# First attention of a two-block model: norm sums as rows of one bank, value units dealt between the heads, the meta corner as one softmax, and a split output product

## The diff under test

The sum of squares of each q/k unit now goes to its own two rows of one 32-row bank, through a shifted slice of a matrix that is zero but for two columns; the root and the inverse are then taken once for all sixteen units, and a product with a 0/1 matrix spreads each unit's rows over the partitions again. The output norm does the same with eight rows. The value units 2 to 7 are placed between the norm, the first logits and the heads. The meta tokens' own logits (16 by 16 in each of 16 head parts) leave the heads and become one softmax over one tile. ScalarE takes over the copies of the head outputs. The output product is split into high and low parts of weights and activations, three passes instead of one whole product. GpSimd builds the small matrices ahead of time; a few semaphores of an earlier stage are merged. Longer runs of removed lines are cut after their first line, since the listing above has them.

```diff
@@ -55,7 +55,7 @@
     ("ffn4_in", 44, 8, 44, 4), ("ffn4_out", 24, 8, 8, 4),
 ]
-IN_PARTS = {_name: {"mix_out": 0, "a_out": 0, "b_out": 0, "b_in": 4}.get(_name, _units) for _name, _units, *_ in PHASES}
+IN_PARTS = {_name: {"mix_out": 0, "b_out": 0, "b_in": 4}.get(_name, _units) for _name, _units, *_ in PHASES}
 UNIT0, OUT0, UNITS, SPLIT0 = {}, {}, {}, {}
 _u = _o = _v = 0
 for _name, _units, _m, _outs, _nb in PHASES:
...
@@ -498,12 +514,14 @@
                                             start=start and k == 0, stop=stop and k == KD - 1)
                 last.then_inc(unit_done, 1)
-            def split(units, b, bank_out, hi, lo, m=KD, k0=0, start=True, stop=True, normed_before=None):
+            def split(units, b, bank_out, hi, lo, m=KD, k0=0, start=True, stop=True, normed_before=None, heads_ready=False):
                 pe.wait_ge(split_done, units)
                 for k in range(m):
                     if normed_before is not None:
                         pe.wait_ge(hw_ready, normed_before + k + 1)
+                    if heads_ready:
+                        pe.wait_ge(o_ready, k + 1)
                     w = slice(k * P, (k + 1) * P)
                     nc.tensor.matmul(bank_out, w_hi[:, b, w], hi(k0 + k), start=start and k == 0, stop=False)
                     nc.tensor.matmul(bank_out, w_hi[:, b, w], lo(k0 + k), start=False, stop=False)
@@ -840,90 +858,171 @@
             ffn(1, 0)
+            def qk_square_sum(i):
+                pe.wait_ge(qk_sq, i + 1)
+                nc.tensor.matmul(ps[0:2 * HEADS, 5, 0:T], pair_mean[:, 2 * (HEADS - 1 - i):2 * (HEADS - 1 - i) + 2 * HEADS],
+                                 sq[:, i % 8, :], start=i == 0, stop=i == HEADS - 1).then_inc(head_stat, 1)
+            def v_unit(j):
+                if j < 2:
+                    pe.wait_ge(acc_free, OUT0["a_in"] + 12 + j + 1)
+                else:
+                    pe.wait_ge(v_copied, j - 1)
+                u = UNIT0["a_in"] + 16 + j
+                split(SPLIT0["a_in"] + 16 + j + 1, u % RING, acc_bank(j % 2, T), *normed(0))
+            def turn_v(j):
+                pe.wait_ge(acc_free, OUT0["a_in"] + 16 + j + 1)
+                for c, (t0, n) in enumerate(CHUNKS):
+                    last = nc.tensor.transpose(ps[0:n, j % 2, c * P:(c + 1) * P], v_a[:, j, t0:t0 + n], ident)
+                last.then_inc(v_turned, 1)
+            def spread_qk(i):
+                hd, part = i // 2, i % 2
+                if i >= 3:
+                    pe.wait_ge(qk_ready, i - 2)
+                row = 2 * (KD * part + hd)
+                rows = pair_rows[0:2 * HEADS, row:row + 2, :].rearrange("p a n -> p (a n)")
+                nc.tensor.matmul(ps[:, 5 + i % 3, 0:T], rows, qk_inv[0:2 * HEADS, 0, :],
+                                 start=True, stop=True).then_inc(head_spread, 1)
+            def a_logits(hd):
+                pe.wait_ge(qk_ready, 2 * hd + 2)
+                if hd >= 1:
+                    pe.wait_ge(soft_in, hd)
+                for c0, n, k0, k1 in ((0, TILE_1, META, TILE_1), (TILE_1, T, TILE_1, T)):
+                    for m in range(2):
+                        q, k = q_a[64 * m:64 * m + 64, hd, k0:k1], k_a[64 * m:64 * m + 64, hd, 0:n]
+                        last = nc.tensor.matmul(ps[:, 3 + m, c0:c0 + n], q, k, start=True, stop=True)
+                        if c0:
+                            last.then_inc(logits_mm, 1)
+            def meta_logits():
+                pe.wait_ge(lam_exp, 1)
+                for m in range(2):
+                    if m:
+                        pe.wait_ge(meta_half, 1)
+                    for hd in range(KD):
+                        i = KD * m + hd
+                        last = nc.tensor.matmul(ps[0:META, 2, i * META:(i + 1) * META], q_a[64 * m:64 * m + 64, hd, 0:META],
+                                                k_a[64 * m:64 * m + 64, hd, 0:META], start=True, stop=True)
+                    last.then_inc(meta_half if m == 0 else meta_mm, 1)
+            def turn_meta():
+                pe.wait_ge(meta_sums, 2)
+                for hd in range(KD):
+                    last = nc.tensor.transpose(ps[0:META, 2, hd * META:(hd + 1) * META], meta_w[0:META, hd, :], ident[0:META, 0:META])
+                last.then_inc(meta_mm, 1)
+            def meta_values():
+                pe.wait_ge(meta_moved, 2)
+                for hd in range(KD):
+                    last = nc.tensor.matmul(ps[:, 2, hd * META:(hd + 1) * META], v_tok[0:META, 0, hd * P:(hd + 1) * P],
+                                            meta_t[0:META, hd, :], start=True, stop=True)
+                last.then_inc(meta_mm, 1)
+            def turn_p(hd):
+                pe.wait_ge(p_ready, hd + 1)
+                if hd >= 1:
+                    pe.wait_ge(p_copied, 2 * hd)
+                w = soft[:, 2 * (hd % 2), :]
+                nc.tensor.transpose(ps[0:META, 5, 0:P], w[:, 0:META], ident)
+                nc.tensor.transpose(ps[0:META, 5, P:SEQ], w[:, TILE_1:TILE_1 + META], ident).then_inc(p_turned, 1)
+                nc.tensor.transpose(ps[:, 6, 0:P], w[:, META:TILE_1], ident)
+                nc.tensor.transpose(ps[:, 6, P:2 * P], w[:, TILE_1 + META:TILE_1 + META + P], ident)
+                nc.tensor.transpose(ps[:, 6, 2 * P:3 * P], w[:, TILE_1 + META + P:TILE_W], ident).then_inc(p_turned, 1)
+            def a_value(hd):
+                pe.wait_ge(p_copied, 2 * hd + 2)
+                pe.wait_ge(v_copied, hd + 1)
+                if hd >= 1:
+                    pe.wait_ge(o_copied, hd)
+                e = slice(hd * P, (hd + 1) * P)
+                o = ps[:, 7, 0:SEQ]
+                nc.tensor.matmul(o, v_tok[0:META, 0, e], p_t0[0:META, hd % 2, :], start=True, stop=False)
+                nc.tensor.matmul(o, v_tok[:, 1, e], p_t1[:, hd % 2, 0:SEQ], start=False, stop=False)
+                nc.tensor.matmul(o[:, P:SEQ], v_tok[:, 2, e], p_t1[:, hd % 2, SEQ:SEQ + P], start=False, stop=True).then_inc(o_mm, 1)
+            def o_square_sum(i):
+                pe.wait_ge(o_sq, i + 1)
+                if i == 0:
+                    pe.wait_ge(meta_moved, 3)
+                last = nc.tensor.matmul(ps[0:KD, 2, 0:T], head_mean[:, KD - 1 - i:2 * KD - 1 - i], sq[:, i, :],
+                                        start=i == 0, stop=i == KD - 1)
+                if i == KD - 1:
+                    last.then_inc(head_stat, 1)
             for e in range(16):
                 straight("a_in", e, normed(0), T, normed_before=None if e else 8 * (NORM["a"] - 1))
                 if e == 0:
                     summed_stats("a", 0)
-            for i in range(16):
...
+                    pe.wait_ge(means_made, 2)
+                else:
+                    qk_square_sum(e - 1)
+            v_unit(0)
+            qk_square_sum(15)
+            pe.wait_ge(acc_free, OUT0["a_in"] + 15)
             pe.wait_ge(lam_in, 1)
-            nc.tensor.matmul(ps[:, 7, 0:2], C("ones")[0:64, :], small[0:64, 0, 0:2], start=True, stop=True).then_inc(lam_mm, 1)
...
+            nc.tensor.matmul(ps[:, 2, 0:2], C("ones")[0:64, :], small[0:64, 0, 0:2], start=True, stop=True).then_inc(lam_mm, 1)
+            v_unit(1)
+            pe.wait_ge(head_inverse, 1)
+            for i in range(4):
+                spread_qk(i)
+            a_logits(0)
+            turn_v(0)
+            turn_v(1)
+            for i in range(4, 8):
+                spread_qk(i)
+            v_unit(2)
+            for i in range(8, 16):
+                spread_qk(i)
+            a_logits(1)
+            pe.wait_ge(qk_ready, 16)
+            meta_logits()
+            for hd in range(8):
+                if hd < 6:
+                    if hd >= 1:
+                        a_logits(hd + 1)
+                    if hd < 5:
+                        v_unit(hd + 3)
+                elif hd == 6:
+                    a_logits(7)
+                if hd == 4:
+                    turn_meta()
+                turn_p(hd)
+                if hd < 6:
+                    turn_v(hd + 2)
+                a_value(hd)
+                if hd == 5:
+                    pe.wait_ge(v_copied, 8)
+                    meta_values()
+                if hd == 6:
+                    for i in range(5):
+                        o_square_sum(i)
+            for i in range(5, KD):
+                o_square_sum(i)
+            pe.wait_ge(head_inverse, 2)
+            for i in range(KD):
                 if i >= 4:
-                    pe.wait_ge(soft_in, i - 3)
...
+                    pe.wait_ge(o_normed, i - 3)
+                nc.tensor.matmul(ps[:, 4 + i % 4, 0:T], ident[0:KD, i:i + 1].broadcast_to([KD, P]), o_inv[0:KD, 0, :],
+                                 start=True, stop=True).then_inc(head_spread, 1)
+            heads = (lambda k: o_hi[:, k, :], lambda k: o_lo[:, k, :])
             for e in range(KD):
                 bank_wait("a_out", e, 4)
                 u = UNIT0["a_out"] + e
```

(250 more changed lines are left out.)

164 lines of the change are left out of this document (18 added, 146 removed).

## The computation

```python
def _diff_attention(h, pos, cid, w_in, qk_norm, lam, subln, lambda_init, rel_bias):
    q, k, v = jnp.split(h @ w_in, [2 * A_HEADS * A_HD, 4 * A_HEADS * A_HD], axis=-1)
    q = _rms_norm(q.reshape(bsz, t, A_HEADS, 2, A_HD), qk_norm[0])
    k = _rms_norm(k.reshape(bsz, t, A_HEADS, 2, A_HD), qk_norm[1])
    v = v.reshape(bsz, t, A_HEADS, A_VD)
...
    def block(qb, qpos):
...
        logits = jnp.einsum("bqhmd,bkhmd->bmhqk", qb, k).astype(jnp.float32) * scale + bias
        visible = cid[None, :] <= _chunk_id(qpos)[:, None]
        p = jax.nn.softmax(jnp.where(visible, logits, NEG_INF), axis=-1)
        pd = p[:, 0] - lam_full * p[:, 1]
        return jnp.einsum("bhqk,bkhe->bqhe", pd.astype(v.dtype), v)
...
    o = _rms_norm(o, subln) * (1.0 - lambda_init)
    return o.reshape(bsz, t, A_HEADS * A_VD)

# in second_block, for each layer
    h = h + mix @ w_out[layer]
    h = h + 0.5 * _swiglu(_rms_norm(h, ln_ffn2[layer]), ffn2_wi[layer], ffn2_wo[layer])
```

## Baseline

| | before |
|---|---|
| median of the runs | 2472.04 us |
| time of the profiled execution | 2469.98 us |
| its span | 2468.1 us |
| PE busy | 2279.5 us (92%) |
| VectorE (DVE) busy | 1697.2 us (69%) |
| ScalarE (ACT) busy | 1141.6 us (46%) |
| mean granted TensorE clock | 0.95 |
| PE / DVE busy, 1444 to 1462 us | 12.52 / 16.96 us |
| PE / DVE busy, 1462 to 1485 us | 11.57 / 21.12 us |
| PE / DVE busy, 1580 to 1594.7 us | 6.22 / 14.44 us |

### Profiler output for the unedited kernel

The page is one execution under the profiler, slowest core; times in us unless marked ns, Lnnn a source line. Parts: engine busy times, 40 slices in busy tenths (PEclk is TensorE's granted clock), DMA queues, the critical chain, the costliest instruction groups (busy, mean ns, idle before and its releaser), DMA issues.

```text
span 2468.1 us, 42892 instructions
## 1 busy us (share of the span) xinstructions
PE 2279.5 (92%) x15408; PEld 2078.7 (84%) x15408; DVE 1697.2 (69%) x3067; ACT 1141.6 (46%) x1631; POOL 247.1 (10%) x153
## 2 busy tenths in 40 slices
PE   6988899999988999999899978799999998778999
PEld 5987799999977788888799966489999996457999
DVE  6799569999759655555886674557666765844774
ACT  4432257777768555555444433334343342233443
POOL 4751100000027000000110000010010010001000
PEclk8998999999989999999899986599999999989999
DMA  4432455656560566666555531045565562202555
GB/s 133 149 96 86 129 163 186 187 182 185 186 198 0 153 188 187 187 187 188 176 172 178 180 102 52 9 145 170 177 181 177 170 189 77 67 1 85 182 184 179
DMA packets 107969, 359.46 MB, mean 146 GB/s; under 512 B 12992, under 2 KB 21568, under 8 KB 107760
## 3 DMA queue, kind: packets, MB, share of 16 engines
q1 hardware_dynamic: 105792, 354.04, 46.5%
q10 hardware_dynamic: 2096, 4.36, 0.5%
HBM read 356.22 MB, written 6.46 MB: 147 GB/s over the span
## 4 chain that ended last, share of the span: by engine, by line
PE 80%; DVE 13%; issue 2%; ACT 2%; POOL 1%; DMA 1%; SPq 0%; DVEq 0%; POOLq 0%; ACTq 0%
PE ps L508 18%; PE ps L510 18%; PE ps L509 18%; PE ps L809 14%; DVE ps L1220 2%; PE ps L497 2%; DVE hot_keys L1457 1%; DVE big L1567 1%; PE ps L1035 1%; PE ps L734 1%; POOL sq L2140 1%; DVE big L1700 1%; PE ps L788 1%; DVE big L1639 1%; PE ps L974 1%
## 5 line engine op out<-in xcount | busy, mean ns | idle before, releaser
L508 PE MATMUL ps<-hw_hi,w_hi 128*128 128x272 f32 (+1 forms) x3104 | 897.6, 289 | 41.6 <-DVE ring_lo L405 12.2
L510 PE MATMUL ps<-hw_hi,ring_lo 128*128 128x272 f32 (+1 forms) x3104 | 892.1, 287 | 0.0
L509 PE MATMUL ps<-hw_lo,w_hi 128*128 128x272 f32 (+1 forms) x3104 | 890.8, 287 | 0.0
L399 ACT ACTIVATE w_hi<-ring 128x1024 fp32r<-128x1024 f32 x612 | 646.3, 1057 | 526.5 <-DMA ring<-in_ffn_in_dram 200.6
L405 DVE TENSOR_TENSOR ring_lo<-ring,w_hi 128x1024 fp32r<-128x1024 f32 x572 | 712.0, 1246 | 212.2 <-ACT w_hi L399 208.6
L508 PEld LDWEIGHTS ps<-hw_hi,w_hi 128*128 128x128 f32 x3104 | 593.1, 191 | 48.7 <-issue 38.9
L510 PEld LDWEIGHTS ps<-hw_hi,ring_lo 128*128 128x128 f32 x3104 | 593.1, 191 | 0.0
L509 PEld LDWEIGHTS ps<-hw_lo,w_hi 128*128 128x128 f32 x3104 | 591.8, 191 | 0.6
L809 PE MATMUL ps<-w_hi,hid_parts 128*128 128x512 f32 x1024 | 279.7, 395 | 2.3 <-DVE hid_parts L1484 2.3
L809 PEld LDWEIGHTS ps<-w_hi,hid_parts 128*128 128x128 f32 x1024 | 192.8, 188 | 47.5 <-issue 2.5
L508 PE MATMUL ps<-gated_hi,w_hi 128*128 128x272 f32 (+1 forms) x704 | 201.7, 287 | 3.6 <-DVE big L1527 3.6
(11 more groups left out here) (355 smaller groups left out, 2531.4 us busy)
## 6 DMA issues: line engine op xcount, KB each, us to landing
ring<-in_ffn_in_dram SPq DMA_DIRECT2D x176, 512.0 KB, 3.5
ring<-in_down_dram SPq DMA_DIRECT2D x128, 512.0 KB, 3.5
ring<-in_up_dram SPq DMA_DIRECT2D x128, 512.0 KB, 3.5
ring<-in_ffn_out_dram SPq DMA_DIRECT2D x96, 512.0 KB, 3.6
ring<-in_a_in_dram SPq DMA_DIRECT2D x24, 512.0 KB, 3.5
ring<-in_xbc_dram SPq DMA_DIRECT2D x16, 512.0 KB, 3.6
ring<-in_conf_dram SPq DMA_DIRECT2D x16, 512.0 KB, 3.5
ring<-in_mix_out_dram SPq DMA_DIRECT2D x16, 512.0 KB, 3.5
```

The costliest lines, as they stand in the source:

```text
L399: nc.scalar.activation(w_hi[:, u % RING, :], ring[:, u % RING, :], ACT.Copy).then_inc(hi_done, 1)
L508: nc.tensor.matmul(bank_out, w_hi[:, b, w], hi(k0 + k), start=start and k == 0, stop=False)
L509: nc.tensor.matmul(bank_out, w_hi[:, b, w], lo(k0 + k), start=False, stop=False)
L510: last = nc.tensor.matmul(bank_out, ring_lo[:, b, w], hi(k0 + k), start=False, stop=stop and k == m - 1)
```

## Timing with the edit

Run time stayed within half a per cent, down by 0.34%.

| | before | after |
|---|---|---|
| median of the runs | 2471.9 us | 2465.13 us |
| ratio to before | | 0.9966, 95% interval 0.9957 to 0.9976 |
| profiled execution / its span | 2469.98 / 2468.1 us | 2459.27 / 2457.4 us |
| mean granted TensorE clock | 0.95 | 0.957 |
| VectorE busy | 1697.2 us | 1666.1 us |

The kernel is 7 to 8 us faster, a third of a per cent; 16 us was forecast. The kernel before was run again beside the changed one, and one execution of each (4470.81 and 3735.79 us) stood far off the others and is left out of the ratio. The stages, each with a view of both traces. The first fence has stretches of the kernel before, cut at the last q/k unit, the first logits, the last value product, the first and the last output unit; the columns are those of the earlier trace rows.

A forecast was written before the change was run, and what follows sets the result against it. No single engine was taken to bound the stretch, which passes between VectorE and a PE-VectorE-PE chain per head. Saved 23, 9 and 8 us, added 21 and 3: net about 16, so 2456 us, range 2438 to 2471.

The forecast's parts named there:

- The inversions off the path: Between q/k units and first head: one inversion of 1.8 us replaces sixteen; the stretch falls from 62 to 39 us, saving 23.
- The norm of the outputs: VectorE stretch for the eight outputs, 1576.2 to 1594.7: one inversion, then scalings and low parts, about 9 us, 9 fewer.
- The price of a sum: Sixteen sums and sixteen spreads, each two TensorE records of 0.255 us: 16 us added, half in the q/k stage.
- The head: Each of eight attention heads goes from 8.34 to about 11 us, 21 us more over eight.
- the meta corner: The meta tokens' own part, taken as its own piece: 3 us more, counted beside the 21 for the heads.
- The rival of a slow head: At TensorE's low clock a head with its value unit takes 14 us, 24 more in all: 2480 us; no separate chance.
- Dealing the value units: Five value units, about 16 us of work, move from ahead of the heads to between them.
- The output product: Split into 24 records of 0.129 us a unit instead of 16 of 0.255: 4.1 to 3.1 us, 8 over eight units.

## Afterwards

### Why the prediction was right, and which of its steps missed

The time, 2465.13 us, lies in the range of 2438 to 2471 us, and the direction was right. The gain was about half of the forecast: 7 us instead of 16. That the total stayed in the range is in part luck, as several misses went against each other. The main cause of the outcome is that the change gains about 43 us outside the eight attention heads and gives 34 of them back inside them, where 24 had been expected. Most of those 34 come of one place in the program's order: VectorE's low part of a weight unit was put ahead of the end of the head's softmax. With nothing but these two swapped, so that the softmax ends first, the heads took 28.9 us less and the kernel 2434.33 us, 31 us less than the changed kernel and 1.5% less than the kernel before.

**The inversions off the path: right.** The prediction took sixteen inversions and scalings as VectorE's chain ahead of the heads, with one inversion left, and 23 us saved from there to the heads. The traces have 22.8, though two of its terms missed by 4 us each and cancelled, as told below. When the sixteen inversions were put back, fifteen of them useless, the kernel took 29 us more, about their own 15 times 1.85 us. The trick works because an inversion takes 1.83 us for 32 rows of 272 columns and 1.84 for 8 rows, as long as one for 128 rows did: sums laid in rows share the instruction. The Trainium skill, "VectorE: DVE Perf Modes", section "First, the fixed hardware budget", describes the reciprocal as an iterative divide in the engine's pipe. In this trace it takes 1.83 us where a scaling of as many columns takes 0.50; the trace shows the length alone, not how the engine divides.

**The norm of the outputs: right.** Forecast 9 us, measured 11.7 between the last value product and the output product. Five of the eight sums now stand ahead of the last head, though, inside the stretch of the heads, so not all of the 11.7 is gained. With the old norm put back there, sums and all, the kernel took 7.7 us more, and its trace was 11.4 us longer from one norm's statistics to the next.

**The price of a sum: too low.** The prediction gave each of the sixteen sums 0.51 us, two records at 0.255 us. Between two split units one costs 0.76 us: unit and sum repeat every 3.79 us, a unit alone every 3.03. The q/k stage grew by 12 us and not by 8; the stretch behind it came out 4 us shorter than forecast, 26.9 and not 31, which by luck hid the miss in the total. With the sums in two runs of eight they took 0.48 us each and the kernel 2459.5 us, though with an interval that overlaps that of the changed kernel.

**The head: the step that failed.** The prediction said 11 us a head, because low parts join VectorE's chain and the value product is no longer hidden. It is 13.1 to 13.9 us in heads 1 to 6 and 12.1 on average with the shorter first and last; the corner apart, the eight heads took 97 us and not 88. Counted was the low part's own 1.2 us: a head with neither unit nor parts took 9.7 us when the value units had been put ahead of the heads, and 9.7 and 1.2 are the 11 of the forecast. Not counted was what the low part waits for. It needs the high part, which ScalarE makes only behind the four exponentials of the next head, and those need the next head's logits and maxima. VectorE stands at the low part meanwhile, with the end of the finished softmax behind it:

```profile
1526.52 1.22 DVE L421 TENSOR_TENSOR ring_lo<-ring,w_hi 128x1024 fp32r<-128x1024 f32 x1 [2.93 <-ACT w_hi L415]
1527.66 0.17 DVE L1705 RECIPROCAL big<-big 128x4 f32<-128x4 f32 x1
```

This is the timeline of VectorE in a head of the changed kernel: idle for 2.93 us on the high part of ScalarE's, 1.22 us of low part, and only then the first step of the softmax's end, whose inputs had been there since the head before. Together 4.1 us in this head. The Trainium skill, "PSUM — Partial Sum Buffer", section "Engine vs sequencer instructions", says that the queues of ScalarE and VectorE are strictly first in, first out. This trace agrees: the ready instruction did not pass the waiting one in those 4.1 us.

Three runs bear on it. With the low part behind the softmax's end, the eight heads took 71.7 us instead of 100.6; their chain still goes through the exponentials and the high part, but by ScalarE's queue, where the copies of the turned weights stand behind them, and no longer through the low part and the end of the softmax. With the value units taken out of the heads and put ahead of them, a head with parts took 13.9 us and one without 9.7. With the output product whole again, which takes the parts out of the last four heads, the kernel took 2454.8 us, 10 us less than the changed kernel, although the product itself got 5.9 us longer.

The forecast of 3 us for the meta corner held: its value product (L928) stands on the chain with 3.5 us, once.

**The rival of a slow head came near for single heads, for another reason.** The prediction's way to a slower kernel was a head of 14 us, from TensorE's low clock with the value unit in it. Heads with a unit and parts came to within 0.6 to 0.9 us of that, all eight together stayed well below, at 97 us without the corner. But TensorE was not the bound: it stood idle for 3.1 to 7.6 us ahead of the turned weights in heads 1 to 6. The clock is in part a consequence. It was granted at 0.67 over the heads of the changed kernel and at 0.79 with the two instructions swapped, the levels being 1.2 and 2.4 GHz, and with the swap the same matmuls were busy for 56.7 us instead of 67.9, while TensorE's waits ahead of turned weights and value products fell from 32.7 to 15.0 us in all. The Trainium skill, "TensorE: Matmul & The Clock Gate", section "HAM oscillation — how this bites in real kernels", tells of waits between bursts of matmuls that put the clock back to its lower level; the two clocks and the two sums of waits agree. Waits are not the whole of it: over the heads of the kernel before the clock was granted at 0.53, with matmul records over 59.3 of 66.9 us, and with the units put ahead of the heads at 0.57. It rose inside the value units: in the heads of the changed kernel the records of their split products go from 0.43 to 0.29 us each within a unit.

**Dealing the value units: free, but for their parts.** With all of them ahead of the heads the kernel took 2466.75 us, 1.6 us more than the changed kernel. So the unit does fill idle time of TensorE, as the change needs: a head with unit and parts took 13.4 us, one with parts alone 13.9. But the parts lengthened each of those heads by 4.2 us, and that cancelled the gain.

**The output product: right mechanism, too large.** The prediction divided 24.52 us by 96 records and got 4.1 us for a whole unit. That stretch began at the low clock, its first unit taking 6.2 us up to VectorE's addition; at the full clock the units followed at 3.67 us, as VectorE's additions of the kernel before show:

```profile
1604.62 0.44 DVE L1139 TENSOR_TENSOR h<-ps,h 128x272 f32<-128x272 f32 x1 [2.29 <-PE ps L497]
...
1608.28 0.44 DVE L1139 TENSOR_TENSOR h<-ps,h 128x272 f32<-128x272 f32 x1 [2.29 <-PE ps L497]
```

Against 3.03 us for a split unit it gains 5.6 us over the product, not 8.

**Not forecast:** 2.6 us at the end. The squares for the next norm now go between the output units, so GpSimd's sum of them is no longer what TensorE waits for at the statistics. No run took this term alone.

### What to carry to other kernels

When filler work is dealt into a loop that is bound by a chain across engines, price not its own time but what it waits for, and who stands behind it in the same engine's queue. A filler that depends on the next round's work, put ahead of the end of this round's, ties the two rounds together. Then look at the other engines' queues too, as the chain can go on through the next one. Here swapping two lines was worth over four times the whole change. Norm statistics of many units can share one root and one inversion if they are laid as rows of one bank, and the sums are cheapest in a run of their own.

### What the runs showed of the hardware that I had not expected

- A 32-bit sum of 272 columns between split products cost TensorE 0.76 us, in a row of its like 0.48 us.
- A 128x128 by 272 product in eight blocks took 3.67 us whole in 32 bits and 3.03 us in three passes of split operands, both at the full clock: a factor of 1.21.
- With the low part behind the end of the softmax the eight heads took 28.9 us less and PE's busy time fell by 11.2 us: the granted clock rose from 0.67 to 0.79, and the value product went from 2.8 to 1.5 us in three of the eight heads and to 2.0 in a fourth. In heads 5 and 6, which have no value unit, it stayed at 2.8.
